# Turned keys in a rotating PSUM bank, row squares and row loads moved ahead, out-projection powers issued earlier, twelve weight blocks cast by the software DMA queue

## The chip, the cores and the metric

The kernel runs on the 8 cores of one Trainium2 chip. Each core does two of the sixteen sequences by itself; nothing passes between cores. The metric is the device time of the slowest core, in microseconds (us), as the median of several runs.

## The reference, cut to what matters

Two layers over `x` (16 x 2048 x 1024). Layer 0 mixes tokens by retention in chunks of 128, layer 1 by a causal convolution of width 31; both have a cross-attention over 256 memory rows and a gate beside it.

```python
for i in range(2):
    h = rmsnorm(x, norm_pre_g[i])
    if i == 0:   # q,k,v,xq,gate = split(h @ ret_w_in); rotary on q and k
        ...      # per head and chunk: scores = q k^T * decay; inner = scores v
        ...      # cross = q state; state = state * decay + k^T v; then normalise
    else:        # u,g,xq,gate = split(h @ conv_w_in)
        ...      # y = silu(layernorm(depthwise_conv(u * sigmoid(g)) + b))
    xa = softmax(xq mem_k^T * scale) mem_v          # 4 heads, 256 memory rows
    y = concat([branch, xa]) * silu(gate)
    x = x + rmsnorm(y @ w_out, norm_post_g[i])
```

## The kernel before, in words

A core's 4096 tokens are cut into eight groups of 512 (k = 0 to 7), each of four tiles of 128 rows (c = 0 to 3). A group passes a retention section (layer 0) and a convolution section (layer 1); the sections come in the order (0,0), (0,1), (1,0), (0,2), (1,1), ..., (0,7), (1,6), (1,7), where (L,k) is layer and group. `walk` writes one order by hand, and each engine's class (PE, DVE, ACT, POOL, SP) issues its own part of each step of that order; engines meet only at semaphores, and each runs its own queue strictly in order.

A retention section (`section0`) starts with 16 projection tiles of the first head pair, then the output projection of the section before (`out_proj`: two column halves `nb`, each with squares on ACT and multiplies on DVE in `out_scale`, PSUM banks 4 to 7). Then come sixteen steps s = 4 hp + c, one for each head pair hp and tile c. Step s issues on TensorE: `ret_keys` (four 128x128 transposes of the next step's queries and keys, `psum<-ident,QK`), `mem_scores` in steps 4 to 11 (`psum<-memkT,xqT`), projection tile A (8 matmuls), `ret_out`, `ret_turn` (three transposes of a normalised output, `psum<-ident,ON`), `ret_scores` of the next step (`psum<-qkT`), projection tile B (8 matmuls), and at the end of steps 6, 8, 10 and 12 `mem_turn` (eight transposes of probabilities, `psum<-ident,P`), in steps 11 to 14 `norm_turn` of a row tile for the next section. In steps 4 to 11 of all groups but the first, A is a query and key tile that DVE empties (rotary) and B a value tile that ACT empties (V).

A convolution section (`section1`) has 8 projection tiles, the output projection of the section before, and then 12 blocks cb. A block issues on TensorE: `conv` (32 matmuls), `up`, two `ln_sum` matmuls, `gate_in`, and one gate tile (`feature`); from cb = 8 on three gate tiles in place of the three. ACT in turn copies and squares the convolution's bank, does tanh of `gate_in` (z), in blocks 6 to 9 the square (`hb,small<-X`) and the scaling (`hb<-X,small`) of one row tile of the next section, and silu of the gate tile (yT). ACT's scaling needs a power that POOL makes from a sum that DVE prepares.

PSUM banks: projections, memory scores (retention), probability turns and some row turns take banks 0, 1, 2 in rotation (`tile_bank`); `fill(key, b)` makes TensorE wait until the last user of bank b has been emptied. Bank 3 serves `ret_keys` and `ret_turn`, bank 4 the scores, 5 and 7 the outputs, 6 the state.

```python
def tile_bank(n=3):
    turn[0] += 1
    return turn[0] % n
```

Weights come as f32 and are used as bf16. A block of weights (8 x 128 rows, 384 or 512 columns) is brought in by one of two ways on first use: *staged* (SP loads f32 quarters into `convT`, ACT and POOL cast two each into the weight buffer `WS`, SP writes it back to DRAM for later groups), or cast by a DMA of POOL's software queue from DRAM to DRAM (`cast()`), after which SP loads it as any later block. `s_cast` is the list of the second kind, in order of first use: 7 blocks before (three of `wfm`, four of `wo`), 12 after. Later uses of a block are plain 1 MB loads into one of three `WS` buffers. Row tiles X are loaded by SP into three buffers.

## Time and profile before

| | |
|---|---|
| three runs | 2796.6, 2797.1, 2809.7 us; median 2797.1 |
| profiled execution | 2821.4 us |
| span of its slowest core (core 5) | 2819.5 us; the eight cores span 2769.4 to 2819.5 |
| mean granted TensorE clock of core 5 | 0.944 |
| TensorE busy in the span | 2369.3 us, 84% |
| VectorE, ScalarE, GpSimd busy | 1222.9, 1294.0, 469.7 us |

The profile is one execution on the chip. PE is TensorE, DVE VectorE, ACT ScalarE, POOL GpSimd, SP SyncE, which issues most DMAs. The span runs from the first to the last instruction of a core. In a timeline a row gives start, time until the last of its instructions ends, engine, line, operation, tiles written and read, the count, and in brackets how long the engine sat idle before it and who released it. PEclk is the share of the full TensorE clock that was granted.

### The profile page before, as it was taken

Reading aid. Unit: us, or ns where it says so; the run is one execution under the profiler, and the core shown is the slowest. Engines: PE = TensorE matmul, PEld = TensorE weight load, DVE = VectorE, ACT = ScalarE, POOL = GpSimd, SP = SyncE. Lnnn points to the kernel's source line nnn. Section 1 sums busy time; section 2 is a strip of 40 time slices with the busy share of each in tenths; the row PEclk is TensorE's granted clock in tenths of the full one; section 3 lists DMA queues with packets and bytes.
Section 4 is the critical chain, followed back from the end, with each engine's and each line's share of the span. In section 5 each row is a group of like instructions: output and inputs, shape, how many; then the busy total and the mean of one; then the engine's idle time right before and its main releaser. Section 6 shows DMA issues by size and latency. Waiting matters only on the chain.

```text
span 2819.5 us, 49448 instructions; the slowest of 8 cores (2769.4 to 2819.5 us)
## 1 busy us (share of the span) xinstructions
PE 2369.3 (84%) x14864; PEld 1136.1 (40%) x14864; DVE 1222.9 (43%) x2970; ACT 1294.0 (46%) x2665; POOL 469.7 (17%) x846
## 2 busy tenths in 40 slices
PE   2778777668988998989988898989988998988885
PEld 1344343223443445434443345434453444433332
DVE  3254252305553267335553257235563257333424
ACT  3465362424463447344463447344463446444342
POOL 2343131111220014001220014001130013100000
PEclk9899899889999999999999999999999999999898
DMA  7985868985448644665447644664537744665653
GB/s 229 264 271 165 228 158 247 241 199 169 152 139 237 199 152 162 203 188 189 143 137 239 195 146 164 193 194 165 180 122 236 212 136 150 206 197 166 214 169 107
DMA packets 205518, 526.11 MB, mean 187 GB/s; under 512 B 24272, under 2 KB 121680, under 8 KB 179408
## 3 DMA queue, kind: packets, MB, share of 16 engines
q1 hardware_dynamic: 195936, 514.73, 58.5%
q0 software_dynamic: 7600, 7.41, 1.9%
q8 instruction: 130, 2.13, 0.3%
q14 instruction: 124, 1.02, 0.1%
q10 hardware_dynamic: 1728, 0.83, 0.1%
HBM read 453.55 MB, written 84.08 MB: 191 GB/s over the span
## 4 chain that ended last, share of the span: by engine, by line
PE 41%; DMA 21%; issue 9%; DVE 9%; ACT 8%; SPq 8%; POOL 3%; ACTq 1%; DVEq 0%; POOLq 0%
PE psum L832 23%; PE psum L1042 12%; DMA glu_s<-stage 12%; SPq L1792 4%; PE psum L838 2%; DMA X<-x 2%; PE psum L935 2%; DMA convT<-conv_w_in 2%; DMA convT<-ret_w_in 1%; DVE G L1139 1%; DVE convT L1173 1%; DMA convT<-ret_w_out 1%; DVE convT L1180 1%; ACT qkT L1490 1%; ACT ON L1456 1%
## 5 line engine op out<-in xcount | busy, mean ns | idle before, releaser
L832 PE MATMUL psum<-hT,WS 128*128 128x512 bf16 x4128 | 1013.2, 396 | 113.1 <-ACT yT L1389 44.0
L832 PEld LDWEIGHTS psum<-hT,WS 128*128 128x128 bf16 x4128 | 398.2, 101 | 633.9 <-issue 243.1
L1042 PE MATMUL psum<-WS,yT 128*128 128x512 bf16 x2048 | 455.3, 383 | 22.7 <-DVE yT L1187 15.8
L832 PE MATMUL psum<-WS,hT 128*128 128x384 bf16 (+1 forms) x2080 | 438.9, 364 | 38.2 <-ACT V L1366 22.8
L1525 POOL TENSOR_TENSOR small<-small,mhalf 128x1 f32<-128x1 f32 x132 | 77.4, 586 | 1412.6 <-DVE small L1285 939.6
L1042 PEld LDWEIGHTS psum<-WS,yT 128*128 128x128 bf16 x2048 | 201.0, 99 | 270.9 <-issue 37.9
L832 PEld LDWEIGHTS psum<-WS,hT 128*128 128x128 bf16 x2080 | 200.9, 100 | 227.7 <-issue 67.8
L1274 DVE TENSOR_TENSOR convT<-psum,gpost 128x512 f32<-128x512 f32 x128 | 88.5, 691 | 442.6 <-ACT junk L1305 441.8
L1548 POOL TENSOR_TENSOR QK<-G 128x512 bf16<-128x512 f32 x128 | 170.5, 1337 | 444.3 <-DVE G L1139 443.3
L1389 ACT ACTIVATE yT<-psum 128x512 bf16<-128x512 f32 x256 | 151.1, 597 | 159.7 <-PE psum L832 159.4
L1150 DVE SCALAR_TENSOR_TENSOR stage<-z,psum 128x512 bf16<-128x512 f32 x96 | 66.0, 687 | 352.7 <-ACT z L1398 352.7
L1305 ACT ACTIVATE junk<-psum 128x512 bf16<-128x512 f32 x128 | 76.4, 597 | 286.2 <-PE psum L1042 285.4
L935 PE MATMUL psum<-G,CW 128*32 128x512 bf16 x3072 | 195.9, 400 | 8.0 <-DMA CW<-cw_s 8.0
L1398 ACT ACTIVATE z<-psum 128x512 f32<-128x512 f32 x96 | 57.2, 596 | 261.5 <-PE psum L832 261.5
L1470 ACT ACTIVATE P<-psum,small 128x256 bf16<-128x256 f32 x256 | 119.8, 480 | 41.4 <-DVE small L1200 41.2
L1305 ACT ACTIVATE hb<-X 128x1024 bf16<-128x1024 f32 x68 | 72.3, 1063 | 142.0 <-DMA X<-x 109.4
L1366 ACT ACTIVATE V<-psum,zs 128x192 bf16<-128x192 f32 x256 | 93.1, 417 | 90.8 <-PE psum L832 90.7
L1456 ACT ACTIVATE ON<-psum,small 128x192 bf16<-128x192 f32 x256 | 116.7, 509 | 34.4 <-POOL small L1594 34.4
L1136 DVE TENSOR_TENSOR G<-psum,cosb 128x512 f32<-128x512 f32 x128 | 88.0, 687 | 98.4 <-PE psum L832 98.3
L1441 ACT ACTIVATE ab<-convT,lnb,lng 128x512 bf16<-128x512 f32 x96 | 78.0, 812 | 102.4 <-DVE convT L1180 99.8
L725 ACT ACTIVATE WS<-convT 128x1024 bf16<-128x1024 f32 (+1 forms) x56 | 55.5, 997 | 141.6 <-DMA convT<-conv_w_in 66.5
L1195 DVE TENSOR_REDUCE small<-psum 128x2 f32<-128x512 f32 x128 | 87.8, 686 | 75.3 <-PE psum L962 75.3
(97 smaller groups left out, 2751.5 us busy)
## 6 DMA issues: line engine op xcount, KB each, us to landing
WS<-wo_s SPq DMA_DIRECT2D x60, 1024.0 KB, 6.3
WS<-wfm_s SPq DMA_DIRECT2D x52, 1024.0 KB, 7.5
G<-glu_s SPq DMA_DIRECT2D x384, 135.0 KB, 3.8
WS<-wug_s SPq DMA_DIRECT2D x42, 1024.0 KB, 6.1
X<-x SPq DMA_DIRECT2D x64, 512.0 KB, 7.5
X<-xm_s SPq DMA_DIRECT2D x64, 512.0 KB, 6.6
WS<-wqk_s SPq DMA_DIRECT2D x28, 1024.0 KB, 6.0
CW<-cw_s SPq DMA_DIRECT2D x96, 256.0 KB, 4.7
```

What stands on the lines that cost most here:

```text
L832: ins = t.matmul(out, lhsT=l, rhs=r, start=(i == 0), stop=(i == len(pairs) - 1))
L935: ins = t.matmul(psum[32 * q:32 * q + 32, b, :], lhsT=CWb[cb % 3][:, q, i, :], rhs=G[:, cb % 3, q, 4 * i:4 * i + T], start=(i == 0), stop= ...
L1042: ins = t.matmul(bank(b), lhsT=yT[:, OUT_ROWS[8 * h + i], h_cols(c)], rhs=w_tile(w)[:, i, :], start=(h == 0 and i == 0), stop=(h == 1 and ...
L1136: v.tensor_tensor(out=t14, in0=p4, in1=cosb[:, c, :].unsqueeze(1).unsqueeze(1).broadcast_to([128, 4, 2, 64]), op=ALU.mult)
L1274: v.tensor_tensor(out=otmp[c][:, 512 * nb:512 * nb + 512], in0=bank(4 + c), in1=gpost[:, L, 512 * nb:512 * nb + 512], op=ALU.mult).then_in ...
L1305: a.activation(out=out, in_=in_, func=AF.Square, accum_out=accum).then_inc(s_sq, 1)
L1366: ins = a.activation(out=V[hp % 2][:, c, h * DV:(h + 1) * DV], in_=bank(b)[:, h * DV:(h + 1) * DV], func=AF.Copy, scale=zs[:, 2 * hp + h:2 ...
L1389: a.activation(out=yT[:, j - 4, :], in_=bank(b), func=AF.Silu).then_inc(s_free[b], 1)
L1456: ins = a.activation(out=ON[r % 2][:, h * DV:(h + 1) * DV], in_=bank(5 + r % 2 * 2)[:, h * DV:(h + 1) * DV], func=AF.Identity, scale=r_rs[ ...
L1470: ins = a.activation(out=P[c % 2][:, h, :], in_=bank(b)[:, q * MEM:q * MEM + MEM], func=AF.Exp, scale=SCALE, bias=p_nm[c % 2][:, h:h + 1], ...
L1548: p.tensor_tensor(out=QK[hp % 2][:, c, :], in0=t1b[c % 2], in1=t2b[c % 2], op=ALU.add).then_inc(s_qk, 1)
L1792: q.dma_start(out=G[32 * o:32 * o + 32, cb % 3, :, 0:540], in_=glu_s[s, cb].rearrange("(q c) t -> c q t", c=32)[:, :, t0 + o + 1:t0 + o + 541]
```

## The change

1. `ret_keys` takes a bank of the rotation 0, 1, 2 in place of bank 3; ACT's copy (qkT) reads that bank.
2. In both kinds of section the row tiles X for the next section are loaded one step or block sooner. In the convolution section the square of a row is placed ahead of `gate_in`, and its scaling behind the gate tile, so that two TensorE tiles lie between them.
3. In the output projection, the sum of squares and its mean are made by DVE right after each multiply of the second half, and the power by POOL there, not in `residual`.
4. The square of the layer norm's mean is made on ACT from the bank, not on DVE from MEAN.
5. Four `wug` blocks (2 to 5) and one `wfm` block of layer 1 go from the staged kind to the kind cast by the software queue: 12 in all. Six casts are issued in section (0,1) (steps r = 17, 20, 22, 25, 27, 30), two in the head of (1,0), four with its `ln_sum` steps as before.

```diff
@@ section0, section1
-        if after is not None and 9 <= s < 13:
-            e.norm_load(after[0], after[1], s - 9)
+        if after is not None and 8 <= s < 12:
+            e.norm_load(after[0], after[1], s - 8)
...
-        if after is not None and 5 <= cb < 9:
-            e.norm_load(after[0], after[1], cb - 5)
+        if after is not None and 4 <= cb < 8:
+            e.norm_load(after[0], after[1], cb - 4)
+        if after is not None and 6 <= cb < 10:
+            e.norm_square(after[0], after[1], cb - 6)
         if cb < 8:
             e.gate_in(k, 4 + cb)
...
-        if after is not None and 6 <= cb < 10:
-            e.norm_square(after[0], after[1], cb - 6)
-            e.norm_row(after[0], after[1], cb - 6)
         if cb >= 4:
             gate(1)
+        if after is not None and 6 <= cb < 10:
+            e.norm_row(after[0], after[1], cb - 6)
@@ which blocks the software queue casts
-            if src[:2] == ("out", 1) or src[:2] == ("fm", 1) and src[2] > 1:
+            if src[:2] == ("out", 1) or src[:2] == ("fm", 1) and src[2] > 0 or src[0] == "ug" and src[1] > 1:
@@ PE
                     def ret_keys(self, r):
                         k, hp, c = r // 16, r % 16 // 4, r % 4
                         t.wait_ge(s_qk, N.at("qk", (k, hp, c)))
-                        fill(("rk", r), 3)
-                        turned(3, QK[hp % 2][:, c, :], 4).then_inc(s_full[3], 1)
+                        b = tile_bank()
+                        fill(("rk", r), b)
+                        turned(b, QK[hp % 2][:, c, :], 4).then_inc(s_full[b], 1)
@@ DVE
                     def ln_stats(self, k):
                         v.wait_ge(*empty(("lm", k)))
-                        v.tensor_tensor(out=VAR[:], in0=MEAN[:], in1=MEAN[:], op=ALU.mult).then_inc(s_ln, 1)
-                        N.up("ln", (k, 0))
-                        v.wait_ge(s_ln, N.at("ln", (k, 0)))
...
                             v.tensor_tensor(out=otmp[c][:, 512 * nb:512 * nb + 512], in0=bank(4 + c),
                                             in1=gpost[:, L, 512 * nb:512 * nb + 512], op=ALU.mult
                                             ).then_inc(s_free[4 + c], 1)
+                            if nb == 1:
+                                v.tensor_tensor(out=o_rs[c], in0=o_ss[c][:, 0:1], in1=o_ss[c][:, 1:2], op=ALU.add
+                                                ).then_inc(s_on, 1)
...
+                                v.tensor_scalar(out=o_rs[c], in0=o_rs[c], scalar1=1.0 / D, scalar2=EPS,
+                                                op0=ALU.mult, op1=ALU.add).then_inc(s_ms, 1)
...
                     def residual(self, L, k, c):
                         i = xnum["r", L, k, c]
-                        v.wait_ge(s_sq, N.at("sq", ("op", L, k, 1, c)))
-                        v.tensor_tensor(out=o_rs[c], in0=o_ss[c][:, 0:1], in1=o_ss[c][:, 1:2], op=ALU.add
-                                        ).then_inc(s_on, 1)
...
@@ ACT
-                        a.activation(out=MEAN[:], in_=bank(5), func=AF.Copy, scale=1.0 / BW).then_inc(s_free[5], 1)
+                        a.activation(out=MEAN[:], in_=bank(5), func=AF.Copy, scale=1.0 / BW)
+                        a.activation(out=VAR[:], in_=bank(5), func=AF.Square, scale=1.0 / BW).then_inc(s_free[5], 1)
@@ POOL
+                        if k == 0 and cb in (1, 3):
+                            cast()
...
-                        if r in (17, 22, 27):
+                        if r in (17, 20, 22, 25, 27, 30):
                             cast()
...
-                    def residual(self, L, k, c):
-                        power(o_rs[c], 1, ("op", L, k, c))
+                    def out_scale(self, L, k, nb):
+                        if nb == 1:
+                            for c in range(NCH):
+                                power(o_rs[c], 1, ("op", L, k, c))
```

TensorE, retention section of group 4, from tile B of step 6 (`psum<-WS2,hT1`) over the turn of the probabilities (P0), the next keys (QK0), the memory scores and tile A of step 7 (`psum<-WS1,hT1`) to `ret_out`. Before:

```order
L832 MATMUL psum<-WS2,hT1 128x384 [waits bank_free1]
L832 MATMUL psum<-WS2,hT1 128x384 x7
L838 MATMUL psum<-ident,P0 128x128 [waits softmax_prob,bank_free2]
L838 MATMUL psum<-ident,P0 128x128 x7
L838 MATMUL psum<-ident,QK0 128x128 [waits rotated_tile,bank_free3]
L838 MATMUL psum<-ident,QK0 128x128 x3
L962 MATMUL psum<-memkT,xqT 128x256 [waits bank_free0]
L962 MATMUL psum<-memkT,xqT 128x256
L832 MATMUL psum<-WS1,hT1 128x512 [waits bank_free1]
L832 MATMUL psum<-WS1,hT1 128x512 x7
L1008 MATMUL psum<-V1,ST1 128x192 [waits bank_free4,bank_free2,state_bf,bank_free7]
```

After:

```order
L833 MATMUL psum<-WS2,hT1 128x384 [waits bank_free1]
L833 MATMUL psum<-WS2,hT1 128x384 x7
L839 MATMUL psum<-ident,P0 128x128 [waits softmax_prob,bank_free2]
L839 MATMUL psum<-ident,P0 128x128 x7
L839 MATMUL psum<-ident,QK0 128x128 [waits rotated_tile,bank_free0]
L839 MATMUL psum<-ident,QK0 128x128 x3
L963 MATMUL psum<-memkT,xqT 128x256 [waits bank_free1]
L963 MATMUL psum<-memkT,xqT 128x256
L833 MATMUL psum<-WS1,hT1 128x512 [waits bank_free2]
L833 MATMUL psum<-WS1,hT1 128x512 x7
L1010 MATMUL psum<-V1,ST1 128x192 [waits bank_free4,bank_free0,state_bf,bank_free7]
```

The instructions and their order are the same; what a fill waits for is not. The keys no longer wait for bank 3. They take a place in the rotation, so that each tile of banks 0 to 2 now waits for the tile three fills back in a longer row: A of step 7 waited for bank 1 and waits for bank 2, which the turned probabilities (P0) hold.

ScalarE, a convolution section with the first row tile of the next section (hb0), from the copy of a convolution bank to that of the next. Before:

```order
L1410 ACTIVATE convT<-psum,dwb 128x512 [waits residual,bank_full3]
L1417 ACTIVATE ysq0<-psum,dwb 128x512 [waits ln_sum_done]
L1398 ACTIVATE z0<-psum 128x512 [waits bank_full2,bank_free0]
L1305 ACTIVATE hb0,small<-X1 128x1024 [waits bank_full1,x_in1,square_sum]
L1333 ACTIVATE hb0<-X1,small 128x1024 [waits rstd]
L1389 ACTIVATE yT<-psum 128x512 [waits bank_full0]
L1410 ACTIVATE convT<-psum,dwb 128x512 [waits bank_full4]
```

After:

```order
L1409 ACTIVATE convT<-psum,dwb 128x512 [waits residual,bank_full3]
L1416 ACTIVATE ysq0<-psum,dwb 128x512 [waits ln_sum_done]
L1304 ACTIVATE hb0,small<-X1 128x1024 [waits bank_full0,x_in1,square_sum]
L1397 ACTIVATE z0<-psum 128x512 [waits bank_full2,bank_free0]
L1388 ACTIVATE yT<-psum 128x512 [waits bank_full0]
L1332 ACTIVATE hb0<-X1,small 128x1024 [waits rstd]
L1409 ACTIVATE convT<-psum,dwb 128x512 [waits bank_full4]
```

The square (`hb0,small<-X1`) stands ahead of tanh (z0), and the scaling (`hb0<-X1,small`) behind silu (yT), where before both stood between tanh and silu.

GpSimd, from the end of section (0,1) through section (1,0): the last step's small operations, quarters of staged blocks (CAST), software casts (DMA) and powers (`mhalf 128x1`). Before, from the first residual of the output projection:

```order
L1525 TENSOR_TENSOR small<-small,mhalf 128x1 [waits mean_square]
L727 CAST WS<-convT 128x1024 [waits bank_full7,stage_in5]
L1525 TENSOR_TENSOR small<-small,mhalf 128x1 [waits mean_square]
L727 CAST WS<-convT 128x1024 [waits stage_in5]
L1525 TENSOR_TENSOR small<-small,mhalf 128x1 [waits mean_square]
L1520 DMA wo_s<-conv_w_out 128x4x512 x2
L727 CAST WS<-convT 128x1024 [waits bank_full0,ws_out2,stage_in5]
L1525 TENSOR_TENSOR small<-small,mhalf 128x1 [waits mean_square]
L727 CAST WS<-convT 128x1024 [waits stage_in5]
L1520 DMA wo_s<-conv_w_out 128x8x512
L727 CAST WS<-convT 128x1024 [waits bank_full0,ws_out0,stage_in5]
L727 CAST WS<-convT 128x1024 [waits stage_in5]
```

After, from the end of the last retention step:

```order
L1598 TENSOR_TENSOR small<-small,mhalf 128x2 [waits variance_eps]
L1601 TENSOR_TENSOR small<-small 128x2 [waits minus_mean]
L1516 DMA wfm_s<-conv_w_in 1024x1x512 x2
L728 CAST WS<-convT 128x1024 [waits bank_full0,ws_out2,stage_in5]
L728 CAST WS<-convT 128x1024 [waits stage_in5]
L1530 TENSOR_TENSOR small<-small,mhalf 128x1 [waits mean_square] x4
L1525 DMA wo_s<-conv_w_out 128x4x512 x2
L1525 DMA wo_s<-conv_w_out 128x8x512
L1525 DMA wo_s<-conv_w_out 128x4x512 x2
L1530 TENSOR_TENSOR small<-small,mhalf 128x1 [waits mean_square] x2
L1525 DMA wo_s<-conv_w_out 128x8x512
L1530 TENSOR_TENSOR small<-small,mhalf 128x1 [waits mean_square] x2
```

Before, the casts of `wo_s` (two of four stand here) are separated by quarters of staged blocks that wait for their stages; after, two casts of `wfm_s` stand ahead of the last staged block, and three of `wo_s` stand right behind the four powers of the output projection.

## Rows read from the trace of the kernel before

**Rows 1.** The page: TensorE's busy time; busy tenths of the DMA engines in 40 slices.

```profile
PE 2369.3 (84%) x14864; PEld 1136.1 (40%) x14864; DVE 1222.9 (43%) x2970; ACT 1294.0 (46%) x2665; POOL 469.7 (17%) x846
...
DMA  7985868985448644665447644664537744665653
```

**Rows 2.** Waits of TensorE over the span: us in total, times, longest.

```profile
PE psum L962 <- ACT P L1470: 68.7, 34, 4.1
...
PE psum L838 <- ACT qkT L1490: 65.8, 66, 3.4
...
PE psum L832 <- ACT yT L1389: 46.0, 23, 6.2
...
PE psum L838 <- DVE yT L1266: 12.6, 22, 1.0
```

**Rows 3.** Windows, sections (1,0) and (1,3): length, busy by engine, PEclk, DMA share, GB/s.

```profile
444.23:668.99 224.76, 158.21 (x974) 67.25 (x972) 46.84 (x110) 74.56 (x140) 23.23 (x30) 0.86 0.82 224
...
1463.90:1624.90 161.00, 144.97 (x974) 63.84 (x972) 47.12 (x110) 63.09 (x128) 5.84 (x12) 0.96 0.67 202
```

**Rows 4.** Timeline of TensorE in section (1,0).

```profile
477.77 8.63 PE L832 MATMUL psum<-hT,WS 128*128 128x512 bf16 x32 [6.88 <-POOL WS L727]
...
558.63 3.57 PE L832 MATMUL psum<-hT,WS 128*128 128x512 bf16 x8 [7.05 <-DVE stage L1150]
...
571.66 3.57 PE L832 MATMUL psum<-hT,WS 128*128 128x512 bf16 x8 [6.45 <-DVE stage L1150]
...
595.73 3.57 PE L832 MATMUL psum<-hT,WS 128*128 128x512 bf16 x8 [10.44 <-POOL WS L727]
```

**Rows 5.** DMA: software queue (packets, MB, share of 16 engines' span); issues, KB, median landing.

```profile
q0 software_dynamic: 7600, 7.41, 1.9%
...
wfm_s<-conv_w_in POOLq DMA_DIRECT2D x3, 1024.0 KB, 20.1
```

**Rows 6.** Waits: ACT for row tiles, whole span; TensorE for ACT's yT, 560 to 680 us.

```profile
ACT hb L1305 <- DMA X<-x: 109.4, 28, 10.5
...
PE psum L832 <- ACT yT L1389: 14.9, 3, 6.2
```

**Rows 7.** Timeline, last row tile in section (1,3): square, scaling, TensorE's next tile.

```profile
1606.70 1.06 ACT L1305 ACTIVATE hb<-X 128x1024 bf16<-128x1024 f32 x1 [5.56 <-DMA X<-x]
...
1608.88 1.15 ACT L1333 ACTIVATE hb<-X,small 128x1024 bf16<-128x1024 f32 x1 [1.03 <-POOL small L1525]
...
1610.66 3.48 PE L832 MATMUL psum<-hT,WS 128*128 128x512 bf16 x8 [2.76 <-ACT yT L1389]
```

**Rows 8.** Timeline, retention group 4: step 7 from tile A, and one row of step 8.

```profile
1409.23 1.89 PE L832 MATMUL psum<-WS,hT 128*128 128x512 bf16 x8
...
1410.95 1.02 ACT L1482 ACTIVATE PT<-psum 128x1024 bf16<-128x1024 bf16 x1
...
1412.61 0.33 PE L838 MATMUL psum<-ident,ON 128*128 128x128 bf16 x3 [1.00 <-ACT qkT L1490]
...
1412.96 1.46 PE L832 MATMUL psum<-WS,hT 128*128 128x384 bf16 x8
...
1414.58 0.73 ACT L1366 ACTIVATE V<-psum,zs 128x192 bf16<-128x192 f32 x2 [1.20 <-PE psum L832]
...
1414.70 1.89 PE L832 MATMUL psum<-WS,hT 128*128 128x512 bf16 x8
```

**Rows 9.** Timeline, the same section: TensorE's turn of the outputs in step 11.

```profile
1435.36 0.33 PE L838 MATMUL psum<-ident,ON 128*128 128x128 bf16 x3 [1.88 <-ACT qkT L1490]
```

**Rows 10.** Timeline, first block of section (1,3), from the last multiply of `out_scale`.

```profile
1512.43 0.69 DVE L1274 TENSOR_TENSOR convT<-psum,gpost 128x512 f32<-128x512 f32 x1 [1.03 <-ACT junk L1305]
...
1514.25 1.28 DVE L1291 SCALAR_TENSOR_TENSOR X<-convT,small,X 128x1024 f32<-128x1024 f32 x1 [0.81 <-POOL small L1525]
...
1515.68 0.69 ACT L1410 ACTIVATE convT<-psum,dwb 128x512 f32<-128x512 f32 x1 [3.36 <-DVE X L1291]
...
1519.43 0.59 PE L962 MATMUL psum<-memkT,xqT 128*128 128x256 bf16 x2 [3.87 <-ACT P L1470]
```

More of the change, by code:

```diff
@@ L1489, in ret_keys @@
                             a.wait_ge(*full(("o", r - 2)))
-                        a.activation(out=qkT[r % 2][:], in_=bank16(3)[:, 0:512].rearrange("p (x t) -> p x t", x=4),
-                                     func=AF.Copy).then_inc(s_free[3], 1)
+                        b = N.full(("rk", r))[0]
+                        a.activation(out=qkT[r % 2][:], in_=bank16(b)[:, 0:512].rearrange("p (x t) -> p x t", x=4),
+                                     func=AF.Copy).then_inc(s_free[b], 1)
                     def out_scale(self, L, k, nb):
@@ L1515, in cast @@
                         p.dma_start(out=w_dst(w), in_=rows(w_in_d[1], 2 * BW + 512 * w[2], 512)).then_inc(s, 16)
+                    elif w[0] == "ug":
+                        p.dma_start(out=wug_s[w[1]][:, :, 0:256], in_=rows(w_in_d[1], 256 * w[1], 256)).then_inc(s, 16)
+                        p.dma_start(out=wug_s[w[1]][:, :, 256:512], in_=rows(w_in_d[1], BW + 256 * w[1], 256)
+                                    ).then_inc(s, 16)
                     else:
@@ L1630, in w_issue @@
                     if src in s_cast:
-                        q.wait_ge(s_cast[src], 32 if src[0] == "out" and src[3] == 0 else 16)
+                        q.wait_ge(s_cast[src], 32 if src[0] == "ug" or src[0] == "out" and src[3] == 0 else 16)
                     else:
```

8 lines of the change are left out of this document (3 added, 5 removed).

## The prediction

> **What bounds the kernel now.** I read the page first, then the waits of TensorE, then windows and timelines where those waits lie. TensorE is busy for 84% of the span, every other engine for under half [rows 1], so what it does not wait for costs nothing. Its idle time has four large names [rows 2]: 68.7 us for ACT's exponentials (bank 7 of the memory scores in the convolution section), 65.8 us for ACT's copy of turned queries and keys (qkT), 46.0 us for ACT's yT, and 12.6 us for DVE emptying bank 3. The 68.7 are touched only through the residual, below. The DMA engines are near full only in the first quarter of the span [rows 1]. There one section stands out: (1,0) takes 224.76 us, (1,3), with the same tiles, 161.00 [rows 3].
>
> The clock goes with the waits. Eight matmuls of 512 columns take 1.89 us at the higher level (2.4 GHz) [rows 8]; after idle times of 7.05, 6.45 and 10.44 us they take 3.57 [rows 4], and after 2.76 us still 3.48 [rows 7], the lower level (1.2 GHz). So an idle time of that length costs about 1.6 us more than it lasts.
>
> **Part 5, the software casts.** In (1,0) TensorE waits 7.05 and 6.45 us for stage tiles whose work stands behind cast quarters on ACT, and 10.44 us for a cast quarter on POOL [rows 4]; 14.9 us more for yT, behind ACT's waits for rows in the same full DMA queues [rows 6]. With ug2 to ug5 and fm1 cast elsewhere, no engine casts for them. What stays: the wait of 6.88 us for the block that is still staged [rows 4], and with the 1.6 of the clock the section could come to about 161.0 + 8.5 = 170, a gain of 55. But the transfers stay. (1,0) has a DMA share of 0.82 over 224.76 us, 184 us of busy engines, against 0.67 x 161.0 = 108 in (1,3): 76 extra [rows 3]. A software cast costs the engines about 1.9% of 2819.5 / 7 = 7.6 us [rows 5]. The extra is four `wo` casts (31) and, so, 45 for six staged blocks, 7.5 each above a plain load. After the change (1,0) keeps one staged block (7.5), the four casts (31) and gets two `wfm` casts that were done before it (15): 108 + 54 = 162 us of transfers. In 170 us that is a share of 0.95, more than either window shows, and three `wo` casts now come in a row. I take 180 us for the section, a gain of **45** (that includes its row waits); bounds 20 (it stays at 205, as if only the three waits of rows 4 were cut) and 58. The section before it takes three more casts, and the two `wfm` casts meet the stages of the block that stays: a loss of **6**, between 0 and 15, by the size of the wait that is there (6.88). A cast lands 20.1 us after issue [rows 5], and the `ug` casts are issued in the steps of (0,1), so TensorE should wait for none of them.
>
> **Part 2, rows.** In blocks 6 to 9 of a convolution section ACT stands still for the row's transfer (109.4 us in 28 waits, four for each of the seven sections with rows) [rows 6], then for DVE and POOL, then scales, and only then empties the gate tile. Rows 7 show one: 5.56 us for X, square, 1.03 for the power, 1.15 of scaling, and TensorE waits 2.76 us for yT and drops to the lower clock. A block is three tiles of 1.9 and a convolution, near 8 us, longer than that wait, so a load issued one block sooner has landed. The square (1.06) then fits beneath `up` and `gate_in` (two tiles of 1.9), its power under the gate tile, and the scaling under the next convolution. Nothing new is queued in front of something that TensorE needs within a tile. SP's fourth load waits for a buffer that the first row frees a block earlier, and the load is behind the glu loads on SP, so these are not held up. TensorE's waits for yT are 46.0 us, 14.9 of them in (1,0) [rows 2, 6]; of the other 31.1 I give 27 to the six later sections, and 9 to the clock behind them (five or six drops of 1.6). I take 30 of these 36: a gain of **30**, bounds 18 and 38. In the retention section the square had its tiles already; there the sooner load changes nothing.
>
> **Part 3, powers.** At the head of a convolution section the chain is: last multiply, sum, mean, POOL's power (0.81 of waiting), the residual at 1514.25, ACT's copy of the first bank at 1515.68, and at its end TensorE's 3.87 us [rows 10]. Powers made in `out_scale` take out 0.8 us of it, in eight sections 6; at the kernel's end once more. Gain **7**, bounds 4 and 12. DVE's eight small operations lie in its waits of 1.03 between multiplies, but for the last pair. Behind POOL's powers stand only operations that need later work of TensorE. In retention the same edit shortens steps 0 and 1; that is in the next part.
>
> **Part 1, keys in the rotation.** This is where I expect a loss. The wait for qkT stands on the turn of the outputs, because both use bank 3; but the scores, the very next instructions, need the same copy. Freeing the turn saves three transposes, 0.2 to 0.3 us where it waited. In exchange a step has one fill more for three banks. Rows 8 give the price in step 7. Tile A starts at 1409.23; in the new order it waits for the bank of the turned probabilities, which ACT copies (PT) from 1410.95 to 1411.97, behind the previous step's V, state and ON copies. A starts at 1412.1, 2.9 us later. From A's start to B's there are 3.73 us with the wait of 1.00 in them, so 2.73 without: B starts at 1414.8, not 1412.96, a loss of 1.9 us. Each section has four such places, after steps 6, 8, 10 and 12. In the last two a row's scaling stands between PT and qkT and the old wait is longer (1.88) [rows 9], so they lose about 0.9. I take 5 us a section for the four. After steps 3, 7 and 9, A waits for tile B of the step before: V ends at 1415.31, A started at 1414.70 [rows 8]: 0.7 each at the place, 0.8 a section after what the turn gives back. Against that stand 1.2 us a section: shorter turns, and 0.65 from the residuals of steps 0 and 1, where DVE waits for the same power as in rows 10. The 12.6 us for bank 3 [rows 2] are not saved, as A then waits for tile B instead. In all 4.6 a section. The clock comes on top: three of the gaps before A would be 2.5 to 2.6 us long (from the end of the memory scores to 1412.1), near the 2.76 that was followed by the lower level, where after 1.00 the tiles run at 1.89 [rows 7, 8]. At about six in ten that is 2.9, less the drops that are there now: 2. So 6.6 us for each of 8 sections, a loss of **53**; bounds 28 (no gap costs clock and each place 1.5 less) and 80 (all three do, and each place costs the full sum).
>
> The Trainium skill, in Perfetto Trace Analysis, Optimizing Tensor Performance, Matmuls, has independent matmul groups rotate through banks so that emptying one overlaps the next group. By that rule the change takes waits away; I weigh it as the third rival. Rows 8 show why I don't follow it here: the copy that a bank waits for is late, not the bank.
>
> Part 4 costs ACT 0.6 us in a stretch where it waits for TensorE and saves DVE 0.7 ahead of a step that waits for ACT's third value tile: nothing, between 0 and 4.
>
> **Sum.** -45 + 6 - 30 - 7 + 53 = -23 us. The profiled execution of before took 2821.4 us (span 2819.5), so one like it would come to 2798; the three runs have a median of 2797.1, which gives **2774**.
>
> **Rivals.** (1) *Slower, by the rotation.* If A's waits cost 12 us in each retention section, 96 in all, the sum is +20: 2817. The point of change is (45 - 6 + 30 + 7) / 8 = 9.5 us a section. For it: every gap is near a length that lost the clock. Against: it needs all three drops and the whole of each delay. 0.12. (2) *The casts only move the transfers.* (1,0) stays at 205 because the DMA engines are full, gain 20 not 45, and the loss before it is 10: +6, 2803, no change. For it the share of 0.95; against it that the steady sections run at 0.67 without a wait for data. 0.13. (3) *The rotation costs nothing*, by the rule above: PT comes early enough, or what A loses the turn gives back. Then -76, 2721; with half of the 65.8 us also gone, 2690. Against it rows 8. 0.15. (4) The forecast, its own range 2745 to 2800: 0.60.
>
> **Numbers.** A measurement of this kernel can tell about 0.5%, 14 us. The forecast gives faster in seven cases of ten, else no change; rival 3 faster; rival 2 no change; rival 1 slower in most. Faster 0.60, same 0.26, slower 0.14. The range from 2718 to 2808 leaves out the far halves of rivals 3 and 1.
>
> **What would show it.** In the profile after: section (1,0) near 180 us, with no wait for a POOL cast but the first; ACT's 109.4 us for X nearly gone and TensorE's for yT under 12; TensorE's waits for qkT now on the scores and fewer; a new wait of tile A for PT, some 2.6 us, 32 times, with half-clock stretches behind many in steps 7 to 11; retention sections 5 to 8 us longer, later convolution sections 5 us shorter. The prediction is wrong if that new wait is absent or under 1 us, or if (1,0) is under 165 or over 200.

## The result: slower by 2.9%, where the forecast was 0.8% faster

The forecast was 2774 us, in a range from 2718 to 2808. Four runs of the changed kernel took 2873.5, 2876.3, 2879.4 and 2904.9 us, beside a median of 2799.8 for the kernel before: the ratio is 1.0293, 95% interval 1.0224 to 1.0362. Executions in which the cores of a die ran at a lower granted clock than usual are left out of all times and ratios here. The profiled execution took 2873.5 us. Its page, for the slowest core (core 0), answers to [rows 1]; the last row is the software queue's, which was [rows 5]:

```profile
span 2872.0 us, 49266 instructions; the slowest of 8 cores (2836.9 to 2872.0 us)
...
PE 2383.7 (83%) x14864; PEld 1142.0 (40%) x14864; DVE 1213.9 (42%) x2962; ACT 1295.5 (45%) x2663; POOL 482.7 (17%) x845
...
DMA  7985889973447553674437643664526734465653
...
q1 hardware_dynamic: 186144, 504.24, 55.1%
q0 software_dynamic: 16960, 12.65, 4.0%
```

TensorE's busy time rose by only 14 us (2369.3 before). The rest of the 52.5 us by which the two spans differ is idle time. Its waits (total us, times, longest) answer to [rows 2]; the last row is ACT's for row tiles, which was 109.4 in [rows 6]:

```profile
PE psum L833 <- ACT PT L1482: 71.4, 32, 3.0
PE psum L963 <- ACT P L1470: 63.3, 32, 3.7
...
PE psum L833 <- DMA WS<-wfm_s: 39.8, 9, 7.7
PE psum L833 <- ACT V L1365: 39.7, 43, 6.4
PE psum L936 <- DMA CW<-cw_s: 27.2, 6, 11.2
PE psum L833 <- POOL WS L728: 22.4, 2, 19.5
...
PE psum L995 <- ACT qkT L1491: 16.4, 18, 2.9
...
PE psum L839 <- ACT ON L1456: 8.9, 24, 1.0
PE psum L833 <- ACT yT L1388: 8.7, 21, 2.9
```

```profile
ACT hb L1304 <- DMA X<-x: 41.9, 12, 11.4
```

What was to go did go, in the main: qkT from 65.8 to 16.4 us, yT from 46.0 to 8.7, ACT's wait for rows from 109.4 to 41.9. In their place stand the wait for PT that was forecast, 32 times at 2.2 us, more of the waits for V (22.8 us before), and three that were not forecast: for feature weights (`wfm`, 7.6 before), for the convolution's taps (`CW`, 8.0 before), and one of 19.5 us for a cast quarter on POOL, where the longest was 10.4.

To see where the time lies I cut each core's trace at the starts of two kinds of matmul, the retention scores and the convolutions, and took the mean over the eight cores. The first column holds the steps of (0,0) and (0,1), the second the stretch from there to the first convolution of (1,0), the third that section's blocks, the fourth the steps of the six later retention sections, then the blocks of (1,1) to (1,5), the last two convolution sections, and the stretches between. These means of one profiled execution each scatter less than single cores do (the eight cores of one kernel span 2769 to 2820 us), but over the many runs of the kernel before the mean span of the eight cores still lies between 2781 and 2800 us, so a few us between two of them say nothing. What lies before the first scores (130.0 us before, 126.7 changed) is in no column but the last:

```
                       0,0+0,1  to (1,0)  (1,0)   6 x ret  5 x conv  last two  between   last conv at
before                  283.6     70.8    156.4    504.4    508.3    259.9     794.0      2707.6
changed                 301.9     88.5    128.8    576.6    497.1    254.9     797.5      2772.1
difference              +18.3    +17.7    -27.6    +72.2    -11.2     -5.0      +3.5       +64.5
```

So the six retention stretches carry the loss, 12.0 us each; and section (1,0) gave back 18 of the 28 us that its blocks gained.

**A retention step after the change.** The place that [rows 8] show (step 7 of group 4), now on core 0:

```profile
1427.25 1.02 ACT L1482 ACTIVATE PT<-psum 128x1024 bf16<-128x1024 bf16 x1
...
1428.41 2.84 PE L833 MATMUL psum<-WS,hT 128*128 128x512 bf16 x8 [2.90 <-ACT PT L1482]
...
1432.01 0.53 PE L839 MATMUL psum<-ident,ON 128*128 128x128 bf16 x3
...
1432.54 1.50 PE L833 MATMUL psum<-WS,hT 128*128 128x384 bf16 x8
...
1434.19 0.73 ACT L1365 ACTIVATE V<-psum,zs 128x192 bf16<-128x192 f32 x2 [4.53 <-PE psum L833]
```

TensorE stands idle for 2.90 us before tile A, where the forecast worked out 2.5 to 2.6 from [rows 8]. A then takes 2.84 us where it took 1.89, and the small matmuls behind it are slower too (the turn of ON 0.53 for 0.33): from A's start to B's there are 4.13 us, not the 2.73 that the forecast used.

Over the eight cores and the six later sections the idle time before A at its four places (steps 7, 9, 11 and 13) is 2.9, 2.5, 2.5 and 1.8 us, and A's eight matmuls took over 2.2 us in 43 of 45, 21 of 42, 20 of 48 and 32 of 48 cases: 2.5 slow tiles a section. In a section PT's waits are 9.2 us and V's 3.5, both new in these steps, and 5.9 of the 7.9 us for qkT are gone.

The length of all steps, each from its scores to the next scores (mean over cores and sections):

```
step          0    1    2    3    4    5    6    7    8    9   10   11   12   13   14    sum
before     3.10 5.97 6.30 4.82 4.79 5.60 5.50 6.20 4.66 6.23 4.71 7.25 5.87 7.05 5.94   84.0
changed    3.50 5.70 6.31 4.91 5.21 5.60 5.08 9.78 5.40 9.01 5.65 8.47 6.77 8.87 5.79   96.0
```

Steps 0 to 6 come out even. The four places after `mem_turn` cost 4.32 (steps 7 and 8), 3.72, 2.12 and 1.67 us, 11.8 in all; the forecast had 5 for them, and 2 for the clock.

**The clock.** Windows over three retention stretches of core 5 after the change (length, busy by engine, PEclk, DMA share, GB/s), then one of before:

```profile
723.46:816.53 93.07, 74.86 (x537) 42.78 (x535) 57.09 (x184) 61.75 (x139) 33.12 (x70) 0.98 0.41 142
...
2368.07:2464.23 96.16, 77.91 (x537) 44.50 (x535) 57.05 (x184) 61.87 (x139) 33.12 (x70) 0.95 0.38 138
...
1053.86:1153.43 99.57, 80.73 (x537) 45.62 (x535) 57.08 (x184) 61.76 (x139) 32.89 (x70) 0.91 0.39 133
```

```profile
735.31:819.01 83.70, 72.88 (x536) 42.48 (x535) 58.32 (x191) 61.23 (x139) 31.54 (x72) 1.00 0.44 158
```

The same instructions take 93.1, 96.2 or 99.6 us as the granted clock falls from 0.98 to 0.91, and TensorE's busy time grows by nearly as much, from 74.9 to 80.7. Over all eight cores 47 of the 48 stretches have 0.91 to 0.98 after the change and one 1.00; the 48 of before have 0.98 to 1.00. On core 0 the six windows have 4.0 us more busy time each than the six of before (77.4 for 73.4) and 7.8 us more idle time: the clock is a third of the loss.

**Section (1,0).** The stretch ahead of its blocks and the blocks, changed (core 0) and before (core 5):

```profile
430.77:520.59 89.82, 62.33 (x270) 26.80 (x271) 14.08 (x30) 16.22 (x34) 10.29 (x17) 0.82 0.93 217
520.59:652.03 131.44, 91.96 (x714) 40.52 (x714) 34.61 (x83) 48.80 (x95) 8.13 (x12) 0.88 0.83 192
```

```profile
430.86:502.36 71.50, 60.32 (x273) 26.10 (x271) 11.81 (x23) 16.95 (x30) 7.77 (x14) 0.91 0.82 242
502.36:660.23 157.87, 100.41 (x715) 42.30 (x714) 37.16 (x90) 56.99 (x109) 17.85 (x22) 0.83 0.86 223
```

Share times length gives the work of the DMA engines: 0.93 x 89.8 + 0.83 x 131.4 = 193 us changed, 0.82 x 71.5 + 0.86 x 157.9 = 194 before. The forecast had it fall by 22. The bytes did fall: GB/s times length gives some 45 MB changed and 52 before, an estimate from the same rows, so the engines were busy longer for each byte. Over the whole span the software queue's time rises by 4.0% of 2872.0 less 1.9% of 2819.5, 61 us, and the hardware queue's falls from this row of before to 55.1%, by 1649 - 1582 = 67 us:

```profile
q1 hardware_dynamic: 195936, 514.73, 58.5%
```

### The profile page after: what moved, and what is told of

Read it like the earlier page. It is cut to its first block, busy times and chain, and to the rows that moved or that the text cites. A ratio compares the mean times of both kernels' runs of the same rounds, so it can differ in the third digit from the quotient of the medians.

```text
span 2872.0 us, 49266 instructions; the slowest of 8 cores (2836.9 to 2872.0 us)
## 1 busy us (share of the span) xinstructions
PE 2383.7 (83%) x14864; PEld 1142.0 (40%) x14864; DVE 1213.9 (42%) x2962; ACT 1295.5 (45%) x2663; POOL 482.7 (17%) x845
## 3 DMA queue, kind: packets, MB, share of 16 engines
q1 hardware_dynamic: 186144, 504.24, 55.1%
## 4 chain that ended last, share of the span: by engine, by line
PE 45%; DMA 20%; issue 8%; DVE 8%; ACT 7%; SPq 6%; POOL 4%; ACTq 1%; DVEq 0%; POOLq 0%
PE psum L833 26%; PE psum L1044 12%; DMA glu_s<-stage 10%; SPq L1801 3%; PE psum L936 2%; DMA WS<-wfm_s 2%; DMA convT<-ret_w_in 1%; DVE G L1141 1%; PE psum L839 1%; DVE convT L1172 1%; POOL small L1598 1%; POOL QK L1553 1%; DMA convT<-ret_w_out 1%; ACT PT L1482 1%; DMA WS<-wo_s 1%
## 5 line engine op out<-in xcount | busy, mean ns | idle before, releaser
L833 PE MATMUL psum<-hT,WS 128*128 128x512 bf16 x4128 | 999.7, 392 | 112.1 <-DMA WS<-wfm_s 39.8
L833 PE MATMUL psum<-WS,hT 128*128 128x384 bf16 (+1 forms) x2080 | 454.5, 372 | 115.7 <-ACT PT L1482 57.5
L1044 PE MATMUL psum<-WS,yT 128*128 128x512 bf16 x2048 | 462.0, 387 | 28.4 <-DVE yT L1186 16.9
L1238 DVE BATCH_NORM_STATS2 small<-psum 128x6 f32<-128x192 f32 x256 | 79.8, 353 | 144.8 <-PE psum L1013 142.8
L1082 DVE TENSOR_TENSOR hT<-psum,gains 128x1024 bf16<-128x1024 bf16 x68 | 83.1, 1222 | 110.4 <-PE psum L839 110.1
L936 PEld LDWEIGHTS psum<-G,CW 128*32 128x32 bf16 x3072 | 77.1, 100 | 123.1 <-issue 63.0
```

The lines of the kernel that those rows point to most:

```text
L833: ins = t.matmul(out, lhsT=l, rhs=r, start=(i == 0), stop=(i == len(pairs) - 1))
L936: ins = t.matmul(psum[32 * q:32 * q + 32, b, :], lhsT=CWb[cb % 3][:, q, i, :], rhs=G[:, cb % 3, q, 4 * i:4 * i + T], start=(i == 0), stop= ...
L1044: ins = t.matmul(bank(b), lhsT=yT[:, OUT_ROWS[8 * h + i], h_cols(c)], rhs=w_tile(w)[:, i, :], start=(h == 0 and i == 0), stop=(h == 1 and ...
```

## The experiments

**Parts alone, and all but one.** Three kernels put one part of the change into the kernel before, one takes a part out of the changed kernel.

```diff
 def ret_keys(self, r):                                  # e1_keys: this alone
-    fill(("rk", r), 3)
+    b = tile_bank()
+    fill(("rk", r), b)                                  # e2_allbutkeys: all but this
```

Keys alone:

> The kernel before with one edit of the change alone: turned keys take their bank from the rotation of three instead of bank 3. Theory A (the rotation is the whole loss, 12 us in each of six retention sections and less in the first two, as the longer stretches of retention steps in the trace of the changed kernel show): 75 to 95 us slower than before, 2875 to 2895. Theory B (the rotation costs the forecast 53 us, and the retention steps are longer for another reason, the sooner row loads or the powers): 45 to 60 slower. Theory C (the rotation costs nothing, and the software casts are the loss): within 10 us of before.

Measured: ratio to before 1.0336, 95% interval 1.0292 to 1.0380, that is 94 us; by the means over the cores 95. The six retention stretches have 570.7 us against 504.4. Theory A holds and the other two fall: this one edit, put into the kernel before, makes the loss.

All but keys:

> The changed kernel with turned keys put back in bank 3, all else as changed. Theory A: what is left of the change gains what the sections outside the retention steps gained, 10 for the section (1,0) net, 15 for the later convolution sections, 8 for the last: 20 to 40 us faster than before, 2760 to 2780. Theory B: still slower than before by 15 to 30, since the retention steps stay long. Theory C: as slow as the changed kernel, 70 to 80 slower than before.

Measured: 0.9926 (0.9897 to 0.9954), 21 us faster than before; retention stretches 510.2. Theory A again, at its lower end, and for the changed kernel it puts the keys at 2772.1 - 2694.8 = 77 us. The stretch ahead of (1,0) stays long, 90.5 us.

Casts alone (the diff of part 5 as it stands in the change):

> The kernel before with the software casts of ug2 to ug5 and fm1 alone (twelve blocks by the software queue). Theory A (the casts gain in the convolution blocks of (1,0) and give most of it back ahead of them): 5 to 20 us faster. Theory B (their forecast was right, and other parts lost it): 35 to 45 faster. Theory C: the casts are the loss, slower by 30 or more.

Measured: 1.0035 (1.0005 to 1.0066): nothing gained, by the means 8 us lost. The blocks of (1,0) gain 17.8, the stretch ahead of them loses 18.9, the steps before it 4.6. No theory's range holds the result; theory A named the two places rightly, but more is given back than was gained. Inside (1,0) a new wait takes part of the gain: 13 to 17 us a core for the taps (`CW`), most of it in blocks 5 and 6 with the `wo` casts under way. The kernel before has none there. The timeline of core 2 shows the place: TensorE, ACT and POOL wait for the quarters of the one block that is still staged; the last three rows are SP's, which issues their loads:

```profile
481.41 8.76 PE L832 MATMUL psum<-hT,WS 128*128 128x512 bf16 x32 [22.76 <-POOL WS L727]
...
478.80 1.06 ACT L725 ACTIVATE WS<-convT 128x1024 bf16<-128x1024 f32 x1 [39.84 <-DMA convT<-conv_w_in]
...
480.12 1.04 POOL L727 CAST WS<-convT 128x1024 bf16<-128x1024 f32 x1 [41.55 <-DMA convT<-conv_w_in]
...
430.39 1.68 SPq L1784 DMA_DIRECT2D glu_s<-stage  x2
...
448.80 2.13 SPq L1798 DMA_DIRECT2D G<-glu_s  x4
...
461.54 4.45 SPq L1654 DMA_DIRECT2D convT<-conv_w_in  x2
```

SP's wait ahead of its loads G (total, times, longest), and then that wait and the same issues in the kernel before, core 1:

```profile
SPq L1792 <- DMA glu_s<-stage: 16.5, 1, 16.5
```

```profile
SPq L1786 <- DMA glu_s<-stage: 4.5, 1, 4.5
```

```profile
426.54 1.67 SPq L1778 DMA_DIRECT2D glu_s<-stage  x2
...
439.92 12.09 SPq L1648 DMA_DIRECT2D convT<-conv_w_in  x6
```

Three casts had been issued on the software queue (at 414, 427 and 428 us), and the last of them landed at 468. Beside them the two stores of 128 KB landed 18 and 19 us after their issue; in the kernel before, with no cast under way, 6 and 5. Over the eight cores it is 14 to 21 us against 5 to 8. SP stood behind them for 16.5 us instead of 4.5, so the staged block's loads were issued 31 us after the stores, not 13, and took 17 us to land. The forecast's 0 to 15 us for meeting "the stages of the block that stays" named the place and not the queue: the small store ahead of the loads.

Rows alone:

> The kernel before with the sooner row loads and the moved square and scaling alone. Theory A (they take out waits for yT, and part of it comes back as waits for weights): 10 to 25 us faster. Theory B (the forecast, without loss): 30 faster. Theory C (the sooner loads lengthen the retention steps): slower by 10 or more.

Measured: 2802.3 and 2804.2 us beside 2800.5 to 2825.9 for the kernel before, too few for an interval. By the means it gains 7.6 us, less than theories A and B said, by the mechanism of theory A: the waits for yT are gone, but TensorE now waits for weights:

```profile
PE psum L833 <- DMA WS<-wfm_s: 50.0, 9, 10.0
```

In (1,2), core 2, the load that it waits for, on SP, and TensorE's tile:

```profile
1245.98 4.30 SPq L1793 DMA_DIRECT2D G<-glu_s  x4
1250.32 0.43 SPq L1796 DMA_DIRECT2D CW<-cw_s  x1
1250.85 0.38 SPq L1689 DMA_DIRECT2D X<-x  x1
1251.38 0.32 SPq L1636 DMA_DIRECT2D WS<-wfm_s  x1
...
1259.54 2.72 PE L833 MATMUL psum<-hT,WS 128*128 128x512 bf16 x6 [6.92 <-DMA WS<-wfm_s]
```

The load stands behind the copies for block 10, and lands 8 us after it is issued. Five such waits in the five middle sections add up to 25.9 us on this core. On the mean over the cores the waits for yT in these sections fall from 20.3 us to nothing and those for `wfm_s` rise from 3.5 to 26.9. In part TensorE is there sooner: it comes to the convolution of block 9 at 77.3 us after the section's first, for 80.5 before. In part the load is later, issued at 78.8 us for 77.0; why SP comes to it later stays open.

**Powers alone** (parts 3 and 4):

> The kernel before with the powers of the post-normalization made in out_scale and the square of the mean on ACT, nothing else. Theory A (the forecast): 4 to 12 us faster, most of it in the convolution sections' heads. Rival (the changed kernel without the key edit is faster by more than casts and rows alone explain, by a mean of 13 us over the cores against +8 and -8, so the powers carry the rest): 12 to 25 us faster.

Measured: 0.9973 (0.9924 to 1.0021), no difference that can be told. By the means of the two profiles 14.0 us are gained, by those of all runs 7, as theory A said: 12.0 in (1,1) to (1,5) and 4.5 in the last two, against 6.5 lost in the six retention stretches, where step 0 takes 3.50 for 3.10 and step 3 5.05 for 4.82. In the head of a convolution section the wait of [rows 10] falls from 3.87 to 3.37:

```profile
1507.27 0.38 PE L962 MATMUL psum<-memkT,xqT 128*128 128x256 bf16 x2 [3.37 <-ACT P L1468]
```

**Two ways to take the sting out of the rotation.** Both are the changed kernel with one edit.

```diff
 def mem_turn(self, L, k, c):                            # e6_pt_bank3, TensorE
-    b = tile_bank()
+    b = 3 if L == 0 else tile_bank()
```

> The changed kernel with one edit: in the retention sections the turned probabilities go to bank 3 and no longer to the rotation, so that keys, tile A and tile B have one bank each in every step. Theory A (the loss is the fourth fill of every second step: it shifts the rotation so that A takes the bank whose copy PT is late): the wait of A for PT is gone, a section's retention steps are back near 84 us or below, and the time is 2750 to 2785, 90 to 110 us under the changed kernel. Rival (keys anywhere in the rotation cost, since A then waits for V and for tile B of the step before): the steps stay above 92 us a section and the time above 2830.

Measured: 0.9975 (0.9934 to 1.0015) against before; the retention stretches are back at 511.5, the wait for PT is gone. Theory A's mechanism holds, its time was some 15 us too low. Keys in the rotation cost the six retention stretches 1.3 us when PT is not in it, and gain nothing. Whether the whole kernel is level with all but keys is not settled: the last convolutions start at 2694.0 and 2694.8, but the ratios are 0.9975 and 0.9926.

```diff
 # e7_pt_first: section0, ACT's order alone changes
+        if 4 < s < 13 and s % 2 == 0:
+            e.mem_turn(0, k, (s - 6) // 2)
         if s < 15:
             e.ret_norm(r)
-        if 4 < s < 13 and s % 2 == 0:
-            e.mem_turn(0, k, (s - 6) // 2)
```

> The changed kernel with one edit, on ACT alone: the copy PT of the turned probabilities stands ahead of the state and ON copies of the step, instead of behind them. Theory A (A waits because that copy stands behind three others, about 1.4 us): the 32 waits of 2.2 us shrink to about 1 us, fewer of them are followed by the lower clock, and the time falls by 30 to 60 us, to 2815 to 2845; the turn of ON then waits about 1 us more where it has no cover. Rival (the copy is late because its matmuls are, or the loss is in the other steps): within 15 us of the changed kernel.

Measured: 1.0012 (0.9966 to 1.0057) against before. The two stretches of retention steps that were longer by 18 and 72 us are at 293.6 and 511.7, so by the start of the last convolution this one edit gives back 71 of the 77 us, more than the 30 to 60 of theory A. The same place, core 7:

```profile
1404.75 1.03 ACT L1482 ACTIVATE PT<-psum 128x1024 bf16<-128x1024 bf16 x1
...
1405.92 1.89 PE L833 MATMUL psum<-WS,hT 128*128 128x512 bf16 x8 [0.54 <-ACT PT L1482]
...
1408.14 0.33 PE L839 MATMUL psum<-ident,ON 128*128 128x128 bf16 x3
...
1408.42 1.46 PE L833 MATMUL psum<-WS,hT 128*128 128x384 bf16 x8
```

PT still has the same bank, and A still waits for it, but 0.54 us. All eight matmuls then run in 1.89 us, A to B takes 2.50, the clock of all six stretches is 1.00, and step 7 takes 5.92. In the six later sections of all eight cores none of the 192 tiles A behind such a wait took over 2.2 us. The rival falls: in the six later sections all but 1.5 of the 66 us sat in one late copy and in what the gap set off. In the first two 7.5 us remain beside all but keys (293.6 and 286.1), and by the ratios (1.0012 and 0.9926) more than that remains in the whole; where it comes from stays open.

**The last staged block cast as well**, in the kernel of all but keys:

```diff
-if src[:2] == ("out", 1) or src[:2] == ("fm", 1) and src[2] > 0 or src[0] == "ug" and src[1] > 1:
+if src[:2] == ("out", 1) or src[:2] == ("fm", 1) or src[0] == "ug" and src[1] > 1:
...
-if r in (17, 20, 22, 25, 27, 30):
+if r in (16, 17, 20, 22, 25, 27, 30):
```

> The changed kernel with keys back in bank 3, and the last block that was still staged ahead of section (1,0), the first of fm1, cast by the software queue too (thirteen blocks; one more cast in the first step of section (0,1)). Theory A (the 19 to 23 us that TensorE waits for that block's cast quarter ahead of the convolution blocks are what the casts give back, and they come from the staged tiles standing on SP behind the glu transfers): that wait is gone, the stretch between the last retention step of (0,1) and the first convolution falls from 90 to about 70 us, and the time is 12 to 25 us under that of the same kernel with the block staged. Rival (the DMA engines are full there, so another transfer is waited for instead): the stretch stays above 85 and the time within 8 us.

Measured: 0.9927 (0.9898 to 0.9956), as without the edit (0.9926). The stretch ahead of (1,0) falls to 79.7 us, half of what theory A said, the steps before it grow by 7.4, and TensorE waits for the same block's plain load instead:

```profile
PE psum L833 <- DMA WS<-wfm_s: 14.5, 1, 14.5
```

The rival is nearer: with a thirteenth cast another transfer is late.

**The weight load ahead of the copies.** On SP, `glu_load` of block 10 moves behind `gate_in` in block 7:

```diff
-        if cb + 3 < 12:
+        if cb + 3 < 12 and cb != 7:
             e.glu_load(k, cb + 3)
...
             e.gate_in(k, 4 + cb)
...
+        if cb == 7:
+            e.glu_load(k, 10)
```

Its expectation, in the kernel of all but keys:

> The changed kernel with keys back in bank 3, and on SP in block 7 of a convolution section the load of the feature weights issued ahead of the loads of the convolution's copies for block 10, instead of behind them. Theory A (part 2 does take the waits for yT out, and then TensorE outruns this weight load, which SP issues only after it has stood for a glu transfer): the five waits of 4 to 7 us for wfm_s in the convolution sections (1,1) to (1,5) fall under 2 us each, those five sections come from 497.5 us in all (mean over the cores) to 475 to 485, and the time is 15 to 30 us under that of the same kernel without this edit, near 2770. Rival (the transfer itself is late, held by the DMA engines or by the place it goes to): the waits stay above 3 us and the time within 8 us.

Measured: 0.9815 (0.9779 to 0.9850); the five sections come to 473.7 us from 497.5, and the waits for `wfm_s` in them to 1.7 us in two on core 3. Theory A holds with a little to spare. On SP (core 3) the load now goes out 3.8 us ahead of the copies, and TensorE has all 16 matmuls in one run:

```profile
1549.26 0.32 SPq L1644 DMA_DIRECT2D WS<-wfm_s  x1
1553.04 2.08 SPq L1801 DMA_DIRECT2D G<-glu_s  x4
...
1553.56 3.62 PE L835 MATMUL psum<-hT,WS 128*128 128x512 bf16 x16
```

The same edit and part 2 alone in the kernel before:

> The kernel before with the sooner row loads and the moved square and scaling (part 2) and the weight load of block 7 put ahead of the copies' loads on SP, nothing else. Theory A (part 2 was right in what it removes and missed the weight load that was next): 22 to 36 us faster than before, against the 8 us that part 2 alone gave by the mean of the cores. Rival: 5 to 12 faster, as part 2 alone.

Measured: 0.9861 (0.9803 to 0.9920), 39 us, and 39.7 by the means, against 7.6 for part 2 alone. Theory A, a little beyond its upper end.

**The best of it**, powers sooner only ahead of convolution sections:

```diff
 def out_scale(self, L, k, nb):                          # POOL; DVE's two operations alike
-    if nb == 1:
+    if nb == 1 and L == 0:
```

> The kernel of the run before it with the powers made in out_scale only ahead of the convolution sections, and in the residual, as before, ahead of the retention sections. Theory (the powers made ahead of retention lengthen its step 0 by 0.40 and step 3 by 0.25 us and the section by 1.1, seen alike in the three kernels that have them): the six later retention stretches return from 510 to 504 us, and the time is 5 to 9 us lower still, near 2763. Rival (that 1.1 us comes from elsewhere): no difference.

Measured: 2746.7 to 2751.5 us, 0.9800 (0.9766 to 0.9833), the lowest ratio of the study. The retention stretches are at 505.5 from 510.6, as the theory says; the two whole times (0.9815 and 0.9800) cannot be told apart. Why powers made sooner lengthen steps 0 and 3 stays open.

Part 5 out of it:

> The same kernel as the run before it, but with seven blocks by the software queue as before the change, so part 5 is out. Theory A (the casts move a wait from the blocks of section (1,0) to the stretch ahead of them and gain nothing): within 8 us of the run before it. Rival (the casts pay once the weight load is no longer late): 12 to 25 us slower than the run before it. Forecast of the prediction: 39 slower.

Measured: 2747.1 and 2760.1 us, too few for an interval; by the means its last convolution starts at 2647.1, the best kernel's at 2651.3. With part 5 it is later by 4 us: +8.1 in the steps, +19.4 ahead of (1,0), -25.8 in its blocks. Theory A holds, and the forecast of 39 us falls.

## Why the prediction was wrong, step by step

```
              forecast   alone, profiles   alone, all runs   in another kernel
1 keys           +53          +95               +95          +77 (changed less all but keys)
2 rows           -30           -8                -5          -40 (before, with the weight load ahead)
3, 4 powers       -7          -14                -7
5 casts          -39           +8               +13           +4 (best with casts less without)
sum              -23          +81               +96          whole change +65, slowest core +52 to +82
```

The second column compares the last convolution's start in two profiled executions, the third the mean span of the eight cores over all runs of a kernel with that of the kernel before on the same chip (two runs for the rows, three to seven for the others). By all runs the changed kernel's mean span, 2861 us, is 84 us above that of all but keys. The parts alone come to more than the whole; why stays open.

- **Part 1, the term that made the loss.** Named rightly: the late copy, the wait and its count; its idle time at the place shown was 2.90 us where 2.6 was said. Mis-sized was "In all 4.6 a section. The clock comes on top ... 2": measured are 7.8 of idle time and 4.0 of clock a section on core 0. Three things were missed. The waits for PT and V came to 12.7 us a section, about the four of 2.6 and three of 0.7 that were forecast, but the forecast let some 8 of them be won back elsewhere, where 5 were. The clock was priced for three gaps at six in ten, 1.8 a section, where 2.5 tiles ran slow, at the fourth place too with only 1.8 us of idle time before it, and the turn, the scores and the outputs behind A ran slower as well (A to B 4.13 for 2.73). And the four places were added as if each ended at tile B, where the steps after them (8, 10, 12) lose 0.7 to 0.9 us more. Rival 1 had the size right, 12 us a section, and was given 0.12.
- **The rule that gave rival 3.** The Trainium skill (Perfetto Trace Analysis, Optimizing Tensor Performance, Matmuls) has groups rotate through banks. The trace agrees with neither the rule nor its opposite: with PT outside the rotation, or copied first, keys in the rotation change the six retention stretches by 1.3 and 1.5 us. The prediction's ground against rival 3, that the copy is late and not the bank, is what these two runs show. What the changed kernel shows stands nearer to another page of the Trainium skill, TensorE: Matmul & The Clock Gate, section "A second HAM failure mode: psum-queue depth-cycling", by which a kernel that cycles through banks can idle often enough between groups to swing between the two clock levels. The windows of 0.98 to 0.91 here agree; and by the copy's place alone they return to 1.00.
- **Part 5, the wrong step, and the largest miss (about 40 to 50 us).** "After the change ... 108 + 54 = 162 us of transfers" took five fewer staged blocks as work that leaves the section. The DMA engines had 193 us to do in it after, 194 before. The price of a software cast was taken as the mean of the seven that were there, 7.6 us. Five more cost the engines 61 us, with 9360 more packets. By the packets' own times the four `ug` blocks cost 10.3 us each, and the other eight 9.1 each where the seven of before cost 7.5, so a packet of 1024 bytes takes longer too (142 ns for 117). The hardware queue's time falls by 67 us, the five staged blocks. So rival 2, "the casts only move the transfers", was the true one for this part, and even its gain of 10 did not come. In place of the three waits that the forecast cut, TensorE waits for the quarters of the block that is still staged (19.5 us), whose loads stand on SP behind the slow stores.
- **Part 2.** The waits for yT went as said, those for rows by six tenths, and 30 us was a fair price (40 with the rest out of the way). The step that failed is "Nothing new is queued in front of something that TensorE needs within a tile": true of ACT, and not asked of SP. The next thing late was the weight load of block 7, 19 us in five sections with the whole change less the keys and 27 with part 2 alone.
- **Parts 3 and 4.** -7 is what all runs give, but in part by luck: the convolution sections gained more than the 0.8 us a head (12.0 and 4.5 us by the profiles), and the 0.65 us a section that step 0 was to gain turned into a loss of 1.1.
- **Its own tests.** "A new wait of tile A for PT, some 2.6 us, 32 times" was met (2.2, 32 times), half-clock stretches behind it too. TensorE's wait for yT "under 12" was met (8.7). "ACT's 109.4 us for X nearly gone" (41.9), "retention sections 5 to 8 us longer" (12), "(1,0) near 180 us" (it fell from 229.4 to 221.3 with the cuts used here, so by 8, where the forecast itself called anything over 200 wrong) and "later convolution sections 5 us shorter" (2.2) were missed. Its chances do not quite add up either: by its rivals' chances "faster" comes to 0.57 and not 0.60, "same" to 0.31 and not 0.26.

## What to carry to other kernels

When an edit moves an operation into a ring of buffers, follow the ring to the copy that frees each place, and look where that copy stands in its engine's queue: here one copy of 1.0 us, moved ahead of the state and ON copies, gave back 71 of the 77 us that the keys had cost. A gap that is long enough to lower TensorE's clock is not priced by itself, but with every matmul behind it until the clock is back. And a wait that is taken away is worth only the distance to the next thing that is late; ask each queue, the one that issues loads too, what it would have ready at the sooner time.

## What the runs showed of the hardware

- The seven software casts of before cost the DMA engines 7.5 us each. In the changed kernel the four `ug` blocks, with packets of 512 bytes, cost 10.3 each, and the eight others, with packets of 1024 bytes, 9.1. No compute engine's time shows it, only the queue's row.
- With three casts just issued, a store of 128 KB landed 14 to 21 us after its issue, where the same store took 5 to 8 with none under way.
- TensorE's clock: an idle time of 2.90 us was followed by eight matmuls in 2.84 us, one of 0.54 us by the same eight in 1.89. Over eight cores, gaps of 2.9 us on the mean were followed by over 2.2 us in 43 of 45 cases, gaps of 1.75 in 32 of 48, and gaps of 0.5 to 0.8 in none of 192. With four of the long gaps in it, a stretch of retention steps had a granted clock of 0.91 to 0.98 in 47 of 48 cases; with the short ones it had 1.00 in all 48.
